# Attention block: index columns first, the key search beside the input product, rotation shared with GpSimd, softmax in groups of four heads

### What is the reference?

```python
def dsa_mixer(h, w_in, w_out):
    proj = h @ w_in                                    # 2120 columns
    q, k, v, qi, ki, wi = jnp.split(proj, offs, axis=-1)   # 1024, 256, 256, 512, 64, 8
    q, k, qi, ki = [apply_rope(a, cos, sin) for a in (q, k, qi, ki)]
    wi = wi * (IDX_HEADS ** -0.5 * IDX_DIM ** -0.5)
    # for each block of 128 queries
    rel = relu(einsum('bthd,bsd->bths', qi, ki))
    score = where(causal, einsum('bths,bth->bts', rel, wi), -inf)
    _, idx = lax.top_k(score, 64)
    att = where(idx <= t, einsum('btngd,btknd->btngk', q, k[idx]) * 0.125, -inf)
    p = softmax(att)
    o = einsum('btngk,btknd->btngd', p, v[idx])
    return o.reshape(bsz, seq, 1024) @ w_out
```

### What was edited?

The input product takes its column blocks in the order 3, 4, 2, 0, 1. VectorE rotates the index columns of both tiles in one set of instructions once blocks 3 and 4 are stored. TensorE turns them between the two halves of block 2 and makes the index scores before block 0. GpSimd rotates the keys and query heads 0 to 7; VectorE rotates heads 8 to 15. Logits, maxima and exponentials go by groups of four heads; tile 0 has 128 columns of probabilities. VectorE copies the turned probabilities, which ScalarE did before. Three halves of the output weights are split before the attention's end. Memory areas are laid out anew.

```diff
+ATT_ORDER = (3, 4, 2, 0, 1)
 # GpSimd
+            def pool_rope(t, c0, nh, dsts):
+                x = proj[:, t, c0:c0 + nh * HD].rearrange("p (h d) -> p h d", h=nh)
+                a, b = pool_t[:, 0, 0:nh, :], pool_t[:, 1, 0:nh, :]
+                cos, sin = rope[:, t, 0:1, :], rope[:, t, 1:2, :]
+                do(pool.tensor_tensor(a, x, cos.to_broadcast([P, nh, HD]), ALU.mult))
+                do(pool.tensor_tensor(b[:, :, 0:32], x[:, :, 32:64], sin[:, :, 0:32].to_broadcast([P, nh, 32]), ALU.mult))
+                do(pool.tensor_tensor(b[:, :, 32:64], x[:, :, 0:32], sin[:, :, 32:64].to_broadcast([P, nh, 32]), ALU.mult))
+                for k, o in enumerate(dsts):
+                    ins = pool.tensor_tensor(o, a, b, ALU.add)
...
+            for t in range(TT):
+                wait_read_out(pool, jobs["att2"] + t)
+                pool_rope(t, 1024, N_KV, [krope[:, t, 0:4, 0:HD], krope[:, t, 0:4, HD:]])
             for t in range(TT):
                 pool.wait_ge(rel_used, 4 * t + 4)
...
+            for t in range(TT):
+                wait_read_out(pool, jobs["att0"] + t)
+                pool_rope(t, 0, 8, [roped[:, t, 0:8, :]])
 # TensorE
+            for n in (3, 4):
+                columns(n, 0)
+                columns(n, 1)
+            columns(2, 0)
+            pe.wait_ge(roped_ready, 1)
+            for t in range(TT):
+                turn(jobs["rTi"] + 2 * t, [roped[:, t, 16 + 2 * i:18 + 2 * i, :] for i in range(4)])
+                turn(jobs["rTi"] + 2 * t + 1, [krope[:, t, 4, :]])
+            columns(2, 1)
...
+            columns(0, 0)
+            columns(0, 1)
+            columns(1, 0)
+            columns(1, 1)
+            for t in range(TT):
+                pe.wait_ge(pool_roped, t + 1)
+                turn(jobs["rTk"] + t, [krope[:, t, i, :] for i in range(4)])
+            for t in range(TT):
+                pe.wait_ge(pool_roped, TT + t + 1)
+                turn(jobs["rTq0"] + t, [roped[:, t, 2 * i:2 * i + 2, :] for i in range(4)])
+            pe.wait_ge(roped_ready, 2)
...
+                for g in range(4):
+                    pe.wait_ge(prob_ready, 4 * t + g + 1)
+                    for s in range(t + 1):
+                        turn(jobs[f"pT{t}"] + (t + 1) * g + s,
+                             [prob[t][:, 4 * g + b, s * P:(s + 1) * P] for b in range(4)])
 # ScalarE
-        AHEAD_OF = {"mlp0": 1, "att": 2, "atto": 0, "mlp1": 2}
+        AHEAD_OF = {"mlp0": 1, "att": 2, "atto": 3, "mlp1": 2}
+            act_split_first(act, "att", q0)
+            act_split(act, q0 + 3)
+            act_split(act, q0 + 4)
+            store(3)
+            act_split(act, q0 + 5)
+            store(4)
+            act_split(act, q0 + 6)
+            act_split(act, q0 + 7)
+            for t in range(TT):
+                turned_out(jobs["rTi"] + 2 * t, qiT[:, 0:4, t * P:(t + 1) * P])
+                turned_out(jobs["rTi"] + 2 * t + 1, kTa[:, 4:5, t * P:(t + 1) * P], 1)
+            store(2)
+            act_split(act, q0 + 8)
             for j in range(8):
...
+                if j == 3:
+                    act_split(act, q0 + 9)
+            store(0)
+            act_split(act, q1)
+            store(1)
+            for name, dst in (("rTk", kTa[:, 0:4]), ("rTq0", qTa[:, 0:4]), ("rTq1", qTa[:, 4:8])):
+                for t in range(TT):
+                    turned_out(jobs[name] + t, dst[:, :, t * P:(t + 1) * P])
+                if name == "rTq0":
+                    act_split(act, q1 + 1)
+            act_split(act, q1 + 2)
...
 # VectorE
+            rope_pairs(1536, 9, [(roped[:, :, 16:24, :], 0, 8), (krope[:, :, 4:5, 0:HD], 8, 9), (krope[:, :, 4:5, HD:], 8, 9)])
+            split_low(q0 + 6)
+            split_low(q0 + 7)
             do(dve.tensor_scalar(wi_col, proj[:, :, 2112:2120], scale_w, None, ALU.mult))
+            split_low(q0 + 8)
             for t in range(TT):
                 for g in range(4):
...
+                if t == 0:
+                    split_low(q0 + 9)
+            kept_keys(0)
+            split_low(q1)
+            kept_keys(1)
+            for t in range(TT):
+                wait_read_out(dve, jobs["att1"] + t)
+            rope_pairs(512, 8, [(roped[:, :, 8:16, :], 0, 8)])
+            split_low(q1 + 1)
+            split_low(q1 + 2)
+            for t in range(TT):
                 dve.wait_ge(keep_causal, t + 1)
+                for k in range(4):
+                    logits(t, k)
+                    if t == 1 and k in (1, 2):
+                        turned_probs(0, 2 * k - 2)
+                        turned_probs(0, 2 * k - 1)
+            attended(0)
+            for g in range(4):
+                turned_probs(1, g)
+            attended(1)
```

More of the change, by code:

```diff
@@ L240, in build @@
         rope = carve(23296, TT, 2, HD)
[L241 to L247, removed]
+        rope_t = carve(23552, 2, TT, 9, HD)
+        pool_t = carve(5120, 2, 8, HD)
+        keep = carve(4096, TT, L)
+        v_tok = carve(4608, TT, 4 * HD)
+        rel = carve(8192, 2, 2, L)
+        idx_s = carve(9216, TT, L)
+        idx_w = carve(9728, TT, L)
+        prob = [carve(14592, N_HEADS, P), carve(24576, N_HEADS, L)]
+        pT = [carve(16640, 1, N_HEADS, P), carve(10240, 2, N_HEADS, P)]
         o_att = carve(8192, TT, D)
@@ L316, in build @@
         roped_ready = sem("roped_ready")
+        pool_roped = sem("pool_roped")
         rel_used = sem("rel_used")
@@ L426, in build @@
             if i == 0:
-                for n in range(5):
+                for n in ATT_ORDER:
                     weights(f"att{n}", A["att_w_in_2"][0], n * WIDE, min(WIDE, ATT_COLS - n * WIDE),
-                            jobs["att"] + 2 * n + 1, split=2)
+                            jobs[f"att{n}"] + 1, split=2)
                 for n in range(2):
@@ L623, in _ @@
                 ).then_inc(gathered[g % GSLOTS], 16)
+            def pool_rope(t, c0, nh, dsts):
[7 more added lines that the diff above has]
+                    ins = pool.tensor_tensor(o, a, b, ALU.add)
+                    if k < len(dsts) - 1:
+                        do(ins)
+                mark(pool, ins, pool_roped)
+            pool.wait_ge(load_rope, 16)
+            for t in range(TT):
+                wait_read_out(pool, jobs["att2"] + t)
+                pool_rope(t, 1024, N_KV, [krope[:, t, 0:4, 0:HD], krope[:, t, 0:4, HD:]])
             for t in range(TT):
@@ L976, in build, with pe_token_half @@
         PASSES = ((0, 0), (0, 1), (1, 0))
[L978 to L992, removed]
-                if m == 0:
-                    last.then_inc(w_used, 1)
+        def pe_token_half(pe, job0, tile, m, cols=WIDE):
+            q = split_no[tile + m]
+            w = w_split[q % SPLIT_SLOTS]
+            pe.wait_ge(w_low, q + 1)
+            for t in range(TT):
+                if m == 0:
+                    wait_bank_free(pe, job0 + t)
+                for k in range(HALF):
+                    for c, (xs_, ws) in enumerate(PASSES):
+                        last = mm(ps(job0 + t)[:, 0:cols], x_split[xs_][:, HALF * m + k, t * P:(t + 1) * P],
+                                  w[:, ws, k, 0:cols], (m, k, c) == (0, 0, 0), (m, k, c) == (1, HALF - 1, 2))
+                if m == 1:
+                    last.then_inc(full(job0 + t), 1)
+            if m == 0:
+                last.then_inc(w_used, 1)
         def pe_mlp(pe, i):
@@ L1039, in pe_attention, with columns, turn @@
             wait_transposed(pe, "att", 0, 2)
-            for n in range(5):
-                pe_token_split(pe, jobs["att"] + 2 * n, tile_no[f"att{n}"], min(WIDE, ATT_COLS - n * WIDE))
-            for t in range(TT):
[L1043 to L1052, removed]
+            def columns(n, m):
+                pe_token_half(pe, jobs[f"att{n}"], tile_no[f"att{n}"], m, min(WIDE, ATT_COLS - n * WIDE))
+            def turn(job, blocks):
+                wait_bank_free(pe, job)
+                for b, x in enumerate(blocks):
+                    last = nc.tensor.transpose(ps(job)[:, b * P:(b + 1) * P], x, ident[:])
+                last.then_inc(full(job), 1)
+            for n in (3, 4):
[3 more added lines that the diff above has]
+            pe.wait_ge(roped_ready, 1)
+            for t in range(TT):
+                turn(jobs["rTi"] + 2 * t, [roped[:, t, 16 + 2 * i:18 + 2 * i, :] for i in range(4)])
+                turn(jobs["rTi"] + 2 * t + 1, [krope[:, t, 4, :]])
+            columns(2, 1)
+            for j in range(4):
+                wait_read_out(pe, jobs["rTi"] + j)
             for t in range(TT):
@@ L1061, in pe_attention @@
                     last.then_inc(full(job), 1)
+            columns(0, 0)
[10 more added lines that the diff above has]
+            for t in range(TT):
+                turn(jobs["rTq1"] + t, [roped[:, t, 8 + 2 * i:10 + 2 * i, :] for i in range(4)])
+            for name in ("rTk", "rTq0", "rTq1"):
+                for t in range(TT):
+                    wait_read_out(pe, jobs[name] + t)
             for t in range(TT):
```

(103 more changed lines are left out.)

47 lines of the change are left out of this document (8 added, 39 removed), and 2 rows, old and new, of the table others.

### What does the profiler show before the change?

The page is one execution under the profiler, slowest core; times in us unless marked ns, Lnnn a source line. Parts: engine busy times, 40 slices in busy tenths (PEclk is TensorE's granted clock), DMA queues, the critical chain, the costliest instruction groups (busy, mean ns, idle before and its releaser), DMA issues. The chain is left out here.

```text
span 2009.1 us, 17726 instructions
## 1 busy us (share of the span) xinstructions
PE 1552.9 (77%) x6307; PEld 1021.2 (51%) x6307; DVE 1162.4 (58%) x2090; ACT 623.8 (31%) x969; POOL 544.6 (27%) x541
## 2 busy tenths in 40 slices
PE   6899989965957677766677738675999795379997
PEld 1445467643823233322233313553998674359985
DVE  2433246734736775777776758594674436356743
ACT  2588252210121222112224321102443332534432
POOL 0100000000547777777777773000000000000000
PEclk8799997877978788888788869788899996679998
DMA  9022323402779999999999997103455530044551
GB/s 340 2 84 84 126 84 136 158 29 78 248 267 371 406 409 406 408 401 407 343 410 409 387 361 270 53 0 125 150 187 189 190 124 8 1 145 132 185 193 58
DMA packets 155998, 420.19 MB, mean 209 GB/s; under 512 B 19100, under 2 KB 19964, under 8 KB 155912
## 3 DMA queue, kind: packets, MB, share of 16 engines
q0 software_dynamic: 73728, 268.47, 34.5%
q1 hardware_dynamic: 71576, 140.84, 20.7%
q10 hardware_dynamic: 10608, 9.77, 1.5%
HBM read 417.98 MB, written 1.05 MB: 209 GB/s over the span
## 5 line engine op out<-in xcount | busy, mean ns | idle before, releaser
L639 PE MATMUL bank<-arena 128*128 128x512 f32 (+7 forms) x1768 | 476.8, 443 | 166.5 <-ACT arena L1363 96.1
L639 PEld LDWEIGHTS bank<-arena 128*128 128x128 f32 (+2 forms) x1768 | 295.1, 220 | 352.9 <-issue 212.9
L639 PE MATMUL bank<-ring,arena 128*128 128x512 f32 x736 | 338.4, 620 | 115.7 <-ACT arena L1363 79.6
L639 PEld LDWEIGHTS bank<-ring,arena 128*128 128x128 f32 x736 | 145.8, 200 | 303.4 <-issue 239.6
L620 POOL DMA_INDIRECT arena<-in_peer_u,arena x144 | 161.1, 1119 | 487.1 <-DVE arena L2067 443.0
L1658 DVE TENSOR_TENSOR w_split<-ring,w_split 128x2048 fp32r<-128x2048 f32 (+1 forms) x78 | 175.1, 2245 | 183.9 <-ACT w_split L1520 183.1
L1658 DVE TENSOR_TENSOR arena<-arena 128x512 f32<-128x512 f32 (+9 forms) x307 | 219.3, 730 | 94.1 <-ACT arena L1245 39.7
L2077 DVE SCALAR_TENSOR_TENSOR arena<-arena 128x1024 f32<-128x1024 f32 x144 | 175.0, 1225 | 82.4 <-DMA arena<-in_peer_u,arena 78.6
L1520 ACT ACTIVATE w_split<-ring 128x2048 fp32r<-128x2048 f32 (+1 forms) x78 | 146.5, 1878 | 189.0 <-PE bank L639 183.2
L639 PE MATMUL bank<-x_high,w_split 128*128 128x256 f32 x1024 | 187.4, 286 | 3.7 <-DVE x_low L1658 3.7
L639 PE MATMUL bank<-arena,ring 128*128 128x256 f32 (+1 forms) x608 | 172.2, 445 | 6.6 <-ACT arena L1199 2.1
(11 more groups left out here) (240 smaller groups left out, 1381.5 us busy)
## 6 DMA issues: line engine op xcount, KB each, us to landing
ring<-in_mlp_w SPq DMA_DIRECT2D x64, 1024.0 KB, 5.4
ring<-in_w_ada SPq DMA_DIRECT2D x24, 1024.0 KB, 7.5
ring<-in_w_in SPq DMA_DIRECT2D x16, 1024.0 KB, 7.6
ring<-in_peer_w_query SPq DMA_DIRECT2D x8, 1024.0 KB, 6.2
ring<-in_att_w_in SPq DMA_DIRECT2D x8, 1024.0 KB, 5.2
ring<-in_w_out SPq DMA_DIRECT2D x4, 1024.0 KB, 6.2
arena<-in_norm_g ACTq DMA_DIRECT2D x8, 512.0 KB, 4.6
ring<-in_att_w_out SPq DMA_DIRECT2D x4, 1024.0 KB, 5.0
```

The lines of the kernel that those rows point to most:

```text
L639: return nc.tensor.matmul(o, lhsT, rhs, start=first, stop=last)
```

### What were the times without the change?

| what | us |
|---|---|
| median of 3 runs | 2008.26 |
| the profiled execution, its own time | 2011.19 |
| its span | 2009.1 |
| busy TensorE, VectorE, ScalarE, GpSimd | 1552.9, 1162.4, 623.8, 544.6 |

### What happened to the run time?

The kernel now needs 1.5% less time.

The changed kernel takes 1980.44 us (median of 4 runs, 1979.87 to 1984.69), against 2007.82 us before (4 runs, 2006.26 to 2014.43): ratio 0.9846, 95% interval 0.9815 to 0.9877. That is 27.4 us faster; 1974 us, between 1960 and 1991, had been forecast. A second set of runs of the same kernel gave 1982.71 us and a ratio of 0.9853 (0.9822 to 0.9884). The profiled execution took 1980.74 us, its span 1978.9 us.

The account below looks back on a forecast made before the run. No engine was full: a serial stretch of 107 us between the products bound the kernel, with VectorE becoming the input product's limit. Terms put the output product's start at 124.5 us against 158.6, 34 us gained: 1974 us, between 1960 and 1991.

Parts of the forecast that it names:

- The main cause: Between the products: index turning and scores (6.3 us), index sums (6.7) and first search (6.4) go beside the input product.
- input product ends: Input product: ends near 57 us instead of 51, with index turning and scores in line on TensorE.
- second search ends: Behind the input product: VectorE's second search, 16 instructions and loads, 9 us with gaps, leads to 66 us.
- then rotation of eight heads and two low halves: After the second search: rotation, about 5 us, and two low halves waiting for ScalarE's copies lead to 79 us.
- then logits, maxima and four copies: After the rotation: logits with their maxima (16.4 us) and four copies (2.8) end near 99 us.
- then values of the first tile and eight copies: After the logits: values of the first tile and eight copies end near 108 us.
- then values of the second tile: Before the output product: values of the second tile stay in full, 11.6 us.
- then scaling and last turning: Just before the output product: scaling and last turning, now without a low half, take 5 us; it starts at 124.5.
- output product's own time: Output product: the gain was counted at its start, 124.5 us against 158.6, with no term for its own length.
- the forecast's likely case: Whole kernel: work moved beside the input product and rotation halved onto GpSimd gain 34 us, giving 1974 us.
- the unlikely bad case: Input product: new TensorE waits bring half clock and GpSimd slows VectorE beside it; product 85 to 90 us, 2010 total.
- The forecast's other side: Input product: waits for rotated index columns and splits halve TensorE's clock for most of 240 matmuls; time 2010 us.

### Why the prediction came close, and where its terms were off

**The main cause was named rightly.** The kernel became 27.4 us faster mainly because the index columns' rotation, turning, scores and sums, and the search of tile 0, the first 128 tokens, now run on VectorE and ScalarE while TensorE works on the input product. With that work and both searches put back behind the product the kernel took 1996.59 us, a ratio of 0.9931 to the kernel before (interval 0.9901 to 0.9962), where the changed kernel has 0.9846 and 0.9853. So a little over half of the gain goes with this one piece. The forecast had put 19.4 us on it: 6.3 for turning and scores, 6.7 for sums, 6.4 for the first search, which the chain before the change has at 6.8. In the trace it is 19.7 of the 26.8 us by which the values of tile 1 come sooner, and 15.8 of the 29.9 us at the end of the output product. (The two profiled executions differ by 30.4 us, the medians by 27.4.)

**The forecast was 1974 us, 34 us gained; 27.4 were measured.** It let the output product start 124.5 us after the input product's start. It started at 131.1, against 158.6 before. Term by term:

| term of the sum | forecast, us | measured, us |
|---|---|---|
| input product ends | 57 | 58.5 |
| second search ends | 66 | 69.4 |
| then rotation of eight heads and two low halves | 13 | 11.0 |
| then logits, maxima and four copies | 20 | 21.9 |
| then values of the first tile and eight copies | 9 | 11.4 |
| then values of the second tile | 11.6 | 12.0 |
| then scaling and last turning | 5 | 5.3, and 0.2 between the copies and the values |
| output product's own time | unchanged at 24.5 | 22.1 |

**The largest miss, 3.4 us, is the end of the second search, and the forecast's way to it was wrong.** It made VectorE the limit of the input product: ten low halves of 2.3 us and the index work were to carry it to 57 us, and the second search, 9 us, to 66. In the trace TensorE held the chain for the first 42.4 us. VectorE made six low halves of 2.3 us and one of 0.46 in the product, as it had before the change (14.7 us for eight, the last two narrow), and was idle for 25 of the 58 us before the first search ended, 4.9 of them in one piece, waiting for halves that ScalarE rounded only after waits for TensorE. The first search ended at 58.0 us all the same, because the last such half stands ahead of the index sums of tile 1 and the search: 57 was near it by luck. Behind it came a low half for the output product, 2.9 us, for which the sum has no term at this place, then the second search in 8.5 us. With the three output halves moved to a later wait of VectorE the second search ended at 66.5 us.

**Two costs are inside these figures that the forecast's likely case put at nothing.** The first is TensorE's clock. With TensorE busy throughout, the granted clock fell to half for 6.8 us within the product, which costs 3.4 us on the chain. It fell during the 48 multiplications of 72 columns, which the new order puts second and the old one last. With the index work put back behind the product, the same 240 multiplications as before the change took 54.03 us instead of 50.63. No kernel moved these columns alone, so their part in it is argued only.

The second is contention between GpSimd and VectorE. The forecast took GpSimd's help as free and kept contention for the unlikely bad case. It is present in the likely case, at a smaller size. With all of GpSimd's rotations given back to VectorE, the second search ended at 66.4 us; a second profile of the changed kernel, whose input product began at the same pace (25.2 us for its first 120 multiplications), had it at 67.9. So 1.4 us are VectorE instructions that waited for GpSimd's. The 1.5 us between the two profiles of the changed kernel are no miss of the forecast: the second began at full clock, 1.00 in the first 15 us, the first at 0.88, and so slowly had the kernel before begun (0.89). The trace shows the form of the waiting: seven index sums of 128 columns took 3.59 us with GpSimd's rotation running and 2.68 without, and a low half took 2.85 us instead of 2.29 when a GpSimd instruction had begun 0.04 us before it. The Trainium skill, page "SBUF — State Buffer", section "Who interferes with whom", states that a VectorE instruction with two inputs in SBUF (the on-chip memory) contends with a GpSimd instruction that reads SBUF, and that the ports they share are an exclusive lock. The trace agrees: what is added is close to what was left of the other engine's instruction, 0.56 us where 0.70 were left of GpSimd's, and 1.9 where 2.1 were left of VectorE's.

The second miss is logits with maxima and copies, 21.9 instead of 20 us. It was priced by the whole-tile maxima, one of 2.30 and one of 4.43 us. In groups they are four of 0.69 and four of 1.22 us, 7.6 us together, and eight negations of 0.17 instead of two. The groups were to pay by letting exponentials run beside logits. With maxima and exponentials by whole tiles instead, the values of the second tile started only 1.7 us later. The copies of turned probabilities on VectorE were worth more: with them back on ScalarE the values started 4.9 us later.

The third, 11.4 instead of 9 us, is the order on TensorE: the values of tile 0 (7.06 us at half clock) stand between the turning of tile 0 and of tile 1, and VectorE sat idle 0.81 and 2.72 us beside them. The forecast added VectorE's work here and no wait.

Against these stand 2.0 us, as one rotation of eight heads took 3.9 us and not 5 and the last low half waited less, and 2.4 us in the output product, which ran at granted clock 1.00 where it had 0.89. The sum took it as unchanged.

**The forecast's other side did not come, though the clock did fall.** It said that waits in the product could bring TensorE to half clock for most of it, 85 to 90 us and 2010 us in all. Over 59 us of the product the granted clock was 0.91, against 0.97 in 51 us before, and TensorE was busy for 58.7 us of it: there were no waits to bring the clock down. It was at half for 6.8 us without them.

**What was given back.** The three low halves for the output weights stand on VectorE just where it holds the chain. With them moved to VectorE's wait for the values, those began at 108.5 us instead of 113.9. Yet the output product ended at 152.0 us, no sooner than in the two profiles of the changed kernel (153.2 and 151.7), because TensorE's clock was lower on the way. Whether the median of 1978.84 us, against 1980.44 and 1982.71, is a gain cannot be told with these spreads. In the same way taking GpSimd's rotation away, or putting the copies back on ScalarE, cost 5.3 and 4.9 us up to the values and nothing at the end of the output product (151.5 and 152.6 us), as the values then ran in 7.33 us. What decides that clock was not settled.

### What carries over to other kernels?

When a serial chain follows a product, look first at which columns of the product its first link needs, compute those first, and fill the other engines' idle time beside the rest. Then follow the chain and do not add up busy time: VectorE was busy for 34.0 of the product's 59 us, and yet it held the chain from 42 us on, since its order put sums and searches behind a low half that had to wait. Everything else put into that order behind this point, such as weights split ahead of need, is paid in full (2.9 us between the searches). A second engine that holds the first one up is help at a discount; here 6.6 us of rotation taken off VectorE cost it 2.3 us of longer instructions, 1.4 of them on the chain. When the blocks of a product change places, look at the granted clock in it again. And judge an edit on the far side of the next TensorE stage, since a few us won before it can be lost to the clock granted in it.

### What did the runs show of the hardware?

- GpSimd and VectorE held each other up. A GpSimd product of 128 columns took 2.39 us instead of 0.45 beside a VectorE subtraction of 2.30 us, and one of 512 columns 3.19 instead of 1.29. VectorE's mask step of 128 columns took 0.78 us instead of 0.23.
- GpSimd's undisturbed product of two inputs took 0.74 us for 256 columns and 1.29 for 512; VectorE's took 0.69 for 512. This is 1.9 times as long. The Trainium skill, page "GPSIMD Engine Reference", section "Engine selection", says about twice as slow for two inputs, and the trace agrees.
- The 64 multiplications of the values of tile 1 took 7.33 us in three kernels and 11.56 to 13.56 us in five profiles of four others. In all of them the granted clock was half through the values of tile 0. It rose to full after them, during the turning of tile 1, and fell again within the values where these took 11.56 us or more. TensorE's idle time just before these values does not tell them apart: 1.53, 1.91 and 2.07 us ahead of values of 7.33 us, and 1.62, 1.77, 1.91, 2.47 and 2.49 us ahead of the longer ones. The granted clock between the two sets of values does sort these eight profiles: 0.73 to 0.76 ahead of values of 7.33 us, 0.82 to 0.84 ahead of 11.56 to 12.11 us, 0.68 and 0.70 ahead of 13.26 and 13.56 us. That is a pattern and not a cause.
- A busy TensorE can lose its clock. In all seven profiles with the new order of column blocks the granted clock fell from 1.00 to 0.50 during 48 multiplications of 72 columns, with TensorE busy in every stretch around it; in the changed kernel it came back 6.8 us later, during multiplications of 512 columns. In the kernel before the same 48 multiplications ended the product at 1.00, and the clock fell 0.4 us after them.
